# RMS norm of a many-stage transformer kernel: square sums per token on one column instead of broadcast matmuls, and an inverse root without ScalarE

## The diff under test

Partial sums of the squares are formed on VectorE (even tiles onto tile 0, odd tiles onto tile 1), in `norm_sums_dve`, which runs ahead of `norm_dve` in all 16 stages. TensorE then takes the squares as the stationary operand and one column of ones as the moving one, so that the sum for each token lands on the token's partition, one column for each 128 tokens. VectorE forms the inverse root on these two columns with the kernel's existing `newton` helper, multiplies the identity by each column, and TensorE multiplies a matrix of ones by these diagonals to spread the scale over all partitions; a copy brings it into `rsb`. The root on ScalarE and its constants are gone. In the Mamba stage the squares on ScalarE stand behind another copy.

```diff
+    def norm_sums_dve(e, st):
+        for k in range(2, KD):
+            e.wait_ge(*a_step[st, "square", k])
+            if k >= 4:
+                e.wait_ge(*v_step[st, "squares", k - 2])
+            e.tt(Q3[:, k % 2, :], Q3[:, k % 2, :], Q3[:, k, :], ALU.add).then_inc(*v_step.up((st, "squares", k)))
+
     def norm_pe(e, st):
-        ps = bk.take(e, (st, "mean"), (a_out, (st, "minus half")))
-        for k in range(KD):
-            e.wait_ge(*a_step[st, "square", k])
-            ins = e.mm(ps[:, 0:T], ones[:, 0:128], Q3[:, k, :], k == 0, k == KD - 1)
+        p0, p1 = (bk.take(e, (st, "mean", n), (v_step, (st, "mean"))) for n in range(2))
+        for k in range(2):
+            e.wait_ge(*v_step[st, "squares", 6 + k])
+            e.mm(p0[:, 0:1], Q3[:, k, 0:128], ones[:, 0:1], k == 0, k == 1)
+            ins = e.mm(p1[:, 0:1], Q3[:, k, 128:256], ones[:, 0:1], k == 0, k == 1)
         ins.then_inc(*summed.up((st, "mean")))
-
-    def norm_root_act(e, st):
-        e.wait_ge(*v_step["eps"])
+        ps = bk.take(e, (st, "scale"), (v_out, (st, "scale")))
+        e.wait_ge(*v_step[st, "diag"])
+        for n in range(2):
+            ins = e.mm(ps[:, n * 128:(n + 1) * 128], ones[:, 0:128], rsb[:, n * 128:(n + 1) * 128], True, True)
+        ins.then_inc(*summed.up((st, "scale")))
+
+    def norm_dve(e, st):
         e.wait_ge(*summed[st, "mean"])
-        e.act(nv[:, :], bank(st, "mean")[:, 0:T], ACT.Sqrt, bias=eps[:, 0:1], scale=1.0 / D).then_inc(
-            *a_out.up((st, "root")))
-        e.act(nm[:, :], bank(st, "mean")[:, 0:T], ACT.Identity, bias=eps[:, 1:2], scale=-0.5 / D).then_inc(
-            *a_out.up((st, "minus half")))
-
-    def norm_dve(e, st):
-        e.wait_ge(*a_out[st, "root"])
-        e.recip(nt[:, :], nv[:, :]).then_inc(*v_step.up())
-        e.wait_ge(*v_step.last)
-        e.tt(rsb[:, :], nt[:, :], nt[:, :], ALU.mult).then_inc(*v_step.up())
-        e.wait_ge(*v_step.last)
-        e.wait_ge(*a_out[st, "minus half"])
-        e.tt(rsb[:, :], rsb[:, :], nm[:, :], ALU.mult).then_inc(*v_step.up())
-        e.wait_ge(*v_step.last)
-        e.stt(rsb[:, :], rsb[:, :], 1.5, nt[:, :], ALU.add, ALU.mult).then_inc(*v_step.up((st, "scale")))
+        for n in range(2):
+            e.wait_ge(*v_step.last)
+            e.ts(nv[:, n:n + 1], bank(st, "mean", n)[:, 0:1], 1.0 / D, 1e-6, ALU.mult, ALU.add).then_inc(
+                *v_step.up(*([(st, "mean")] if n else [])))
+        newton(e, nt[:, 2:4], nv[:, 0:2], nm[:, 0:2], nt[:, 0:2], (st, "root"))
+        e.wait_ge(*v_step[st, "root"])
+        for n in range(2):
+            e.ts(rsb[:, n * 128:(n + 1) * 128], ident, nt[:, 2 + n:3 + n], None, ALU.mult).then_inc(
+                *v_step.up(*([(st, "diag")] if n else [])))
+        e.wait_ge(*summed[st, "scale"])
+        e.copy(rsb[:, :], bank(st, "scale")[:, 0:T]).then_inc(*v_out.up((st, "scale")))
...
         def dve(e):
             adaln_gains_dve(e, st, l, s)
+            norm_sums_dve(e, st)
             norm_dve(e, st)
             adaln_dve(e, st, l, s, True)
...
         def act(e):
             norm_act(e, st)
-            norm_root_act(e, st)
             adaln_act(e, st, l, s, Hh)
             glu_act(e, G_)
...
         def act(e):
-            norm_act(e, st)
+            e.wait_ge(*x_new[st - 1, 7])
             e.wait_ge(*landed(c_dt))
             e.act(w_dt[0], c_dt.dst, ACT.Copy).then_inc(*x_hi.up((st, "dt weights")))
-            norm_root_act(e, st)
+            norm_act(e, st)
             adaln_act(e, st, l, 1, Hh)
             steps = softplus_act(e)
```

More of the change, by code:

```diff
@@ L366, in build_program @@
     gs = sb("gs", 16)
-    eps = sb("eps", 2)
     ring = sb("ring", NSLOT * SLOT)
@@ L709, in scaled_dve @@
     def scaled_dve(e, st, tag, lo, gain):
-        e.wait_ge(*v_step[st, "scale"])
+        e.wait_ge(*v_out[st, "scale"])
         for k in range(KD + 1):
@@ L2732, in vector_program @@
         e.fill(nv[:, :], 1.0).then_inc(*v_step.up())
-        e.fill(eps[:, 0:1], 1e-6).then_inc(*v_step.up())
-        e.fill(eps[:, 1:2], -0.5e-6).then_inc(*v_step.up("eps"))
         e.fill(selg[:, :], 0.0).then_inc(*v_step.up())
```

## The program it belongs to

```python
def rms_norm(x, g):
    xf = x.astype(jnp.float32)
    y = xf * lax.rsqrt(jnp.mean(xf * xf, axis=-1, keepdims=True) + NORM_EPS)
    return (y * g.astype(jnp.float32)).astype(x.dtype)

def adaln(x, g, shift, scale):
    return rms_norm_2(x, g) * (1 + scale[:, None, :]) + shift[:, None, :]

def swiglu(h, w_in, w_out):
    a, b = jnp.split(h @ w_in, 2, axis=-1)
    return (jax.nn.silu(a) * b) @ w_out
```

## Baseline

| | |
|---|---|
| time, median of 3 runs (lowest to highest) | 4263.56 us (4260.36 to 4271.24) |
| profiled execution: time, span | 4271.24 us, 4269.4 us |
| busy: TensorE matmul, weight load | 3950.0 us (93%), 3580.3 us (84%) |
| busy: VectorE, ScalarE, GpSimd | 2712.8 us (64%), 1806.8 us (42%), 1418.9 us (33%) |
| chain that ended last | PE 79%, DVE 15%, ACT 4%, issue 1% |
| DMA moved | 664.39 MB, mean 156 GB/s |

### One profiled run, no edit

How to read it: one execution, slowest core, us unless ns; L and a number is a source line. 1 busy time by engine, 2 the same in 40 slices (tenths; PEclk the granted TensorE clock), 3 DMA queues, 4 the chain that set the end, 5 groups by cost and what they waited for, 6 DMA issues and landing times.

```text
span 4269.4 us, 69626 instructions
## 1 busy us (share of the span) xinstructions
PE 3950.0 (93%) x29100; PEld 3580.3 (84%) x29100; DVE 2712.8 (64%) x4877; ACT 1806.8 (42%) x3060; POOL 1418.9 (33%) x794
## 2 busy tenths in 40 slices
PE   7998998989989898989999998989999999899899
PEld 7658997679989886769999868989869999767699
DVE  4446776467767766557777957767657743765543
ACT  3233444334444443234444734444444444432343
POOL 2003443034425432015444432435304444420143
PEclk9659998699999998989999989999969999979899
DMA  5104663146636530016565413757516644210143
GB/s 203 55 2 177 251 237 124 55 171 242 244 148 266 217 106 25 1 60 266 222 268 222 148 65 148 269 205 276 197 56 236 264 167 173 94 40 1 44 165 114
DMA packets 63688, 664.39 MB, mean 156 GB/s; under 512 B 7056, under 2 KB 7568, under 8 KB 7952
## 3 DMA queue, kind: packets, MB, share of 16 engines
q1 hardware_dynamic: 63376, 659.94, 40.9%
HBM read 658.86 MB, written 1.05 MB: 155 GB/s over the span
## 4 chain that ended last, share of the span: by engine, by line
PE 79%; DVE 15%; ACT 4%; issue 1%; POOL 0%; DMA 0%; SPq 0%; DVEq 0%; ACTq 0%
PE pb L271 77%; PE pb L278 3%; DVE wp L228 2%; DVE wk L240 2%; DVE wk L228 2%; ACT wp L266 2%; DVE sq L240 1%; DVE ada_acc L240 1%; DVE hT L240 1%; ACT wk L266 1%; DVE sq L228 1%; DVE nt L258 1%; DVE hx L240 1%; DVE hx L228 0%; DMA ring<-weights 0%
## 5 line engine op out<-in xcount | busy, mean ns | idle before, releaser
L271 PE MATMUL pb<-hx,wp 128*128 128x256 f32 x15744 | 1993.0, 287 | 127.6 <-DVE hx L228 60.3
L271 PEld LDWEIGHTS pb<-hx,wp 128*128 128x128 f32 x15744 | 1953.3, 195 | 149.7 <-issue 127.4
L228 POOL TENSOR_TENSOR wp<-ring,wp 128x512 fp32r<-128x512 f32 (+1 forms) x596 | 1252.0, 2117 | 2137.3 <-ACT wp L266 2137.3
L266 ACT ACTIVATE wp<-ring 128x1024 fp32r<-128x1024 f32 x936 | 941.1, 1046 | 280.7 <-PE pb L271 272.6
L228 DVE TENSOR_TENSOR wp<-ring,wp 128x1024 fp32r<-128x1024 f32 (+1 forms) x670 | 796.5, 1206 | 381.7 <-ACT wp L266 380.9
L271 PE MATMUL pb<-ex,wp 128*128 128x256 f32 x5856 | 764.8, 288 | 16.8 <-DVE ex L228 16.8
L271 PEld LDWEIGHTS pb<-ex,wp 128*128 128x128 f32 x5856 | 729.7, 195 | 38.6 <-issue 36.0
L240 DVE SCALAR_TENSOR_TENSOR ada_acc<-ring,cact,ada_acc 128x384 f32<-128x384 f32 x576 | 530.7, 985 | 60.3 <-ACT ada_acc L266 60.3
L271 PE MATMUL pb<-wk 128*128 128x128 f32 (+8 forms) x3136 | 493.5, 329 | 16.2 <-ACT wk L266 7.2
L271 PEld LDWEIGHTS pb<-wk 128*128 128x128 f32 (+4 forms) x3136 | 343.6, 192 | 161.9 <-issue 97.6
L228 DVE TENSOR_TENSOR sq<-sq,pb 128x256 f32<-128x256 f32 (+1 forms) x360 | 161.5, 449 | 324.0 <-ACT sq L266 276.8
(11 more groups left out here) (173 smaller groups left out, 2875.8 us busy)
## 6 DMA issues: line engine op xcount, KB each, us to landing
ring<-weights SPq DMA_DIRECT2D x385, 1536.0 KB, 6.5
ring<-weights SPq DMA_DIRECT2D x41, 1024.0 KB, 4.8
ring<-weights SPq DMA_DIRECT2D x4, 512.0 KB, 10.1
cst<-consts SPq DMA_DIRECT2D x1, 2032.0 KB, 11.9
ring<-weights SPq DMA_DIRECT2D x1, 1280.0 KB, 5.4
prm<-params SPq DMA_DIRECT2D x1, 1258.0 KB, 7.5
ring<-weights SPq DMA_DIRECT2D x1, 1152.0 KB, 5.0
xT<-xT_in SPq DMA_DIRECT2D x1, 1024.0 KB, 4.9
```

The costliest lines, as they stand in the source:

```text
L228: return self.real.tensor_tensor(out, a, b, op) if self.real else Uncounted()
L266: return self.real.activation(out, a, func, bias=bias, scale=scale, accum_out=accum)
L271: return self.real.matmul(out, l, r, start=start, stop=stop, skip_group_check=skip)
```

## Measured

The kernel now needs 0.79% more time.

The changed kernel takes 4298.99 us (median of 4 runs, 4298.27 to 4301.55), against 4266.14 us for the one before (4 runs, 4260.36 to 4271.24): a ratio of 1.0079, with a 95% interval from 1.0061 to 1.0096, so it is slower by some 33 us. The profiled execution of the changed kernel has a span of 4304.0 us, 34.6 us more than before.

A forecast was written before the change was run, and what follows sets the result against it. The serial path at 16 seams, where TensorE waits for normalised activations, sets the loss: 1.4 us per seam, 22 us over 16, less some at the start and stages without gains, giving 4283 us, between 4262 and 4300.

The forecast's parts named there:

- the additions: Six 128x256 VectorE additions behind the last residual, 0.41 to 0.44 us each, ending near 4066.3, where the matmuls ended before.
- thirteen small steps: VectorE steps on one or two columns behind the one-column matmuls, at about 0.2 us each, 2.5 us.
- 1.4 us: Last feed-forward seam: first scaled tile near 4071.5 instead of 4070.1; over 16 seams 22 us.
- TensorE's two trips: In each seam: one-column matmuls with hand-over about 0.7 us, two 128-column fp32 matmuls about 0.9 us.
- The kernel's start and the stages without gains: Places where the loss would be some less than the 1.4 us per seam; no size given.
- nothing for the table loads: Root's loads on ScalarE, 1.28 us each, lie inside the time of the sums of squares, so removal counts nothing.
- the strongest way to a faster kernel: 32 loads delay TensorE, 1.28 us each: 41 us back against 22, time 4245 us; chance of faster 0.09.

## Afterwards

### Why the prediction was right about the direction, and what it mis-sized

The prediction was that the kernel would be slower, 4283 us and between 4262 and 4300. It took 4298.99 us: the direction held, the range held by 1 us, and the loss was 33 us where some 19 had been forecast.

**The main cause of the measured loss.** TensorE has no products to work on between the last residual of a stage and the first normalised tile of the next, so each microsecond of the norm there is a microsecond of the kernel. The change made this stretch longer in all 16 stages: from 6.73 to 8.95 us on average over 15 of them, +35.6 us in all, while the span grew by 34.6 us. Half of it (1.13 us per stage) is that the mean comes later, since six additions on VectorE wait for the last residual while the wide matmuls had started before it, and the matmuls behind the additions run at half the clock in many stages. The other half (1.09 us) is that thirteen small steps, two diagonals, another trip through TensorE and a copy take longer than root, reciprocal and one wide Newton step. With six of the small steps left out these stretches became 19.7 us shorter, and the kernel took 1.0050 times the time before instead of 1.0079 (the intervals overlap). With the additions taken out of the changed kernel, and all eight tiles summed by one-column matmuls, the stretches became 10.0 us shorter, at 1.0058 times. With the additions alone put into the kernel before, the stretches grew by 22.9 us and the time by a factor of 1.0050.

**Right: a serial chain, not busy shares.** The prediction summed what stands one behind the other. Thirteen small steps at about 0.2 us, 2.5 us, were forecast; in the last feed-forward stage of the changed kernel they took 2.42 us (4100.37 to 4102.79). The Trainium skill, "VectorE: DVE Perf Modes", section "The TRN2 errata — SBUF-src ops pay a fixed extra latency per instruction", says that VectorE operations that read SBUF pay an extra fixed cost per instruction. The trace agrees: an operation on two columns takes 0.16 us and one on 256 columns 0.42 us, so with 128 times fewer columns it still takes over a third of the time.

**Mis-sized: one place stood for sixteen.** The prediction worked out 1.4 us from the last feed-forward stage and multiplied by 16. There the sum came out right, 7.13 to 8.45 us, 1.32 us more, though partly by luck, as two errors cancelled: the additions ended 0.6 us earlier than forecast, and TensorE's two trips took 0.95 and 1.38 us instead of 0.7 and 0.9. And that place was among the longest before. In five others the mean was taken up after 2.86 us rather than 3.45, since the wide matmuls had started 0.79 us ahead of the last residual instead of 0.20, and in two, behind the stages that mix in the second input, after 2.2 to 2.3 us. Those two lost 4.0 and 3.2 us. The kernel's start and the stages without gains were forecast to lose less; of these four, two did (0.85 and 0.94 us), the first lost 2.3 us, and one is the 4.0. In the Mamba stage, where the squares were moved behind a copy, it was 3.8 us.

**Mis-sized: TensorE's trips.** Behind the additions the prediction allowed 0.7 us for the one-column matmuls and 0.9 us for the two matmuls of 128 columns that spread the scale over the partitions. The additions ended earlier (in most stages 2.77 us behind the last residual instead of 3.3, starting 0.33 us apart), but the one-column matmuls and their hand-over took 0.87 us at best and 1.58 to 1.69 in ten stages, and the spread 1.38 us. Two stretches of the changed kernel, over the one-column matmuls, show it. In the tenth of the 16 stages (columns: window, us, then busy us and records of PE, PEld, DVE, ACT, POOL, then the granted clock, DMA share and GB/s):

```profile
2654.60:2655.70 1.10, 1.01 (x8) 0.97 (x8) 0.28 (x1) 0.00 (x0) 0.00 (x0) 1.00 0.98 402
```

In the fourteenth:

```profile
3452.50:3454.40 1.90, 1.81 (x8) 1.78 (x8) 0.28 (x1) 0.00 (x0) 0.00 (x0) 0.50 0.00 0
```

The same eight records take 1.01 us at the full clock, 2.4 GHz, and 1.81 us at the half one, 1.2 GHz. TensorE had been idle while VectorE added, for 2.62 us ahead of the first and 3.21 us ahead of the second. The length of that idle time alone does not tell which clock follows: in the eighth stage the records took 1.02 us at a granted clock of 1.00 behind 3.21 us, in the seventh 1.84 us at 0.50 behind 2.62 us. In ten of the 16 stages they took 1.73 to 1.84 us, and the spread's matmuls took 1.19 to 1.22 us in all; the granted clock was 0.50 to 0.54 there, but for the first stage, which ran before the trace's records of the clock begin. With extra matmuls in the idle times these took 1.05 and 0.71 us in most stages, and 11.8 us of the loss in the norms came back, though the kernel as a whole took 1.0078 times the time before, as without them. The Trainium skill, "TensorE: Matmul & The Clock Gate", section "Part 1: The HAM clock gate", says that the low clock is the default and activity lifts it; the shorter times with extra matmuls agree.

**Nearly right: nothing for the table loads.** The prediction counted nothing for the loads, and named as the strongest way to a faster kernel that those for the root had delayed TensorE, worth 41 us. In the kernel before, the load ended ahead of TensorE's sum in 14 of the 16 norms, by 0.1 to 1.3 us. In the first norm it began only behind the sum, and in the third it ended 0.5 us behind it (start us, us, engine, line, operation):

```profile
722.75 2.75 PE L271 MATMUL pb<-sq,ones 128*128 128x256 f32 x7
...
724.77 1.28 ACT L266 ACT_TABLE_LOAD   x1
...
726.07 0.47 ACT L266 ACTIVATE nv<-pb,eps 128x256 f32<-128x256 f32 x1
```

So on the way to the scale the loads cost less than 2 us in all. The change took 22 of 46 loads away. With a root put back on ScalarE, on data that nobody reads, all 46 came back, and the kernel took 1.0098 times the time before: slower again, not faster, and in the trace the excess over the changed kernel is 1.8 us in the norms and 9.5 us inside the Mamba stage. So beside these 2 us no run shows a gain from the loads that the loss covers.

**Open.** With the iteration of the root cut from three steps to one, and with extra matmuls that keep TensorE busy, the norms of all 16 stages were 3.9 us longer than before, and the kernel some 15 us slower. The two traces differ by 3.2 us outside the norms; where the rest of the 15 us went, in executions without a trace, is not known. Why the granted clock inside the Mamba stage differs between kernels is open too.

### What to carry to other kernels

Where all engines wait for one chain, count its links and hand-overs, not its arithmetic: a VectorE step on two columns took 0.16 us here and one on 256 columns 0.42 us, so three small steps cost more than a wide one, and work that could overlap what comes before (sums as tiles arrive) is worth more than less work that cannot. Work out the price at several places where the change acts before multiplying, because what overlapped before differs from stage to stage. Price matmuls that follow an idle stretch of TensorE at the half clock as well.

### What the runs showed of the hardware

The Mamba stage, untouched behind its norm, was between 289.8 and 313.1 us long in eight traces, in step with the time in which TensorE was granted the half clock there: 26.7 us in the shortest, 41.0 before, 58.5 in the changed kernel, 78.6 in the longest. Two such stretches, with the shorter one from the kernel with one step of the root (columns as above):

```profile
2344.70:2636.30 291.60, 270.93 (x1869) 232.68 (x1867) 211.33 (x394) 150.13 (x260) 94.75 (x72) 0.96 0.32 116
```

and the longer from the one with the table loads put back:

```profile
2350.30:2663.50 313.20, 293.00 (x1868) 241.32 (x1868) 213.06 (x394) 153.40 (x264) 94.69 (x72) 0.87 0.29 104
```

The records and VectorE's busy time are nearly the same; the granted clock is 0.96 and 0.87. This spread of 23 us in one stage, which goes with the clock, is two thirds of the effect that was measured here, so the spans of two traces alone do not show what a change did. There is one trace of each kernel; how far the stage varies between executions of the same kernel was not seen.

Small VectorE operations were slower beside a busy GpSimd: in the norm of the attention stage on shared keys, while GpSimd worked on 128x384 tiles, four of the two-column steps took 0.32 to 0.43 us instead of 0.16, and two of the six additions 0.72 instead of 0.42, so that all six took 2.70 us instead of 2.09. That GpSimd is the cause was not tested.
